# Gated-delta stage: where the fill products stand between the levels of a blocked triangular inversion

## The chip, the cores and the metric

One Trainium2 chip, one of its cores. The metric is the device time of one execution in microseconds; the time before is the median of three runs. The engines are TensorE (PE; its weight loads are PEld), VectorE (DVE), ScalarE (ACT), GpSimd (POOL), and the queue that issues loads (SP). Each engine works through its own instructions in order; semaphores order them against each other.

## The reference, cut to what matters

One layer of a hybrid backbone over 512 latent and 128 context tokens: adaLN, an input projection, a gated DeltaNet branch and a Hyena branch, an output projection, and a 16-expert mixture. The change touches the DeltaNet branch only, which is, for 4 heads of 128 in two scan directions:

```python
def chunk_gated_delta(q, k, v, g, beta, s0):
    # S_t = a_t (I - b_t k_t k_t^T) S_{t-1} + b_t k_t v_t^T,  o_t = S_t^T q_t
    gc = jnp.cumsum(g, -1)
    decay = jnp.exp(jnp.where(incl, gc[..., :, None] - gc[..., None, :], -jnp.inf))
    kb = k * beta[..., None]
    lower = jnp.where(strict, einsum('bhncd,bhnsd->bhncs', kb, k) * decay, 0.0)
    rhs = jnp.concatenate([v * beta[..., None], kb * jnp.exp(gc)[..., None]], -1)
    sol = triangular_solve(eye + lower, rhs, left_side=True, lower=True, unit_diagonal=True)
    u, w = sol[..., :dv], sol[..., dv:]
    a_intra = einsum('bhncd,bhnsd->bhncs', q, k) * decay
    def step(s, xs):                       # lax.scan over the chunks
        v_new = ui - wi @ s
        o = (qi * exp(gi)) @ s + ai @ v_new
        s = s * exp(gl) + (ki * exp(gl - gi)).T @ v_new
```

## The kernel before, in words

The stage runs over NT = 5 tiles of 128 tokens (p = 0 to 4); the kernel's chunk is a whole tile. The two directions (r = 1 and r = 0, always in this order, R_ORDER) walk the tiles of the latent tokens from opposite ends, and the fifth tile is the context. Each direction has four banks of PSUM, bank[4r] to bank[4r+3]. All matmuls have one line, L680, a helper (transposes have their own, L595 and L601).

The inverse of (identity + lower triangle) is built by doubling. minus_L (VectorE, L1795) makes minus the triangle from the key products KK and the decays; turn_L (TensorE) turns its 64 x 64 blocks; blend 0 (VectorE, L1828, copy_predicated under a mask) starts the inverse from the identity that ScalarE has written (identity, L1276). Levels 1 to 5 (lev; FINAL is 6) then double the block size within the two halves of 64:

- W: per head and half one small product, triangle by inverse, into bank[4r]; ScalarE copies it to dW (copy_W, L1300).
- MMU: two small products per head and half with dW, into bank[4r+1] and bank[4r+2]; then the blend (VectorE) takes the blocks of this level into the inverse and its transpose, which the next level's W reads.

Level 6 joins the halves: a last W, its copy, the product U (dW by inverse), VectorE's copy of U (L1878) and ScalarE's copies of the blocks that stand (L1324). Then V (inverse by right-hand side), the scaling of V on ScalarE (VN, L1346), the outputs with the state's update (three products a head), and outputs on VectorE (L1806, L1809, L1818).

Between W and MMU of a level stand the fills, full-array work of the same tile, one kind a level, direction 0 one level behind direction 1 (LAG): query_key, turn_values (only for the pairs in V_TILES), turn_keys, keys_on_state, and next_R, the decay product of the next tile. They go through bank[4r+3], each read by VectorE or ScalarE before the next: masked_product (L1838), values (L1308), scaled_keys (L1315), less_predicted (X, L1850), state_decay (L1281), log_decays (L1787), decays (L1273). The key products KK of the next tile are issued after the last W, into bank[4r+1]. Waits are on counts: every engine's steps have names, and tables (PES, ACTS, DVES) turn a name into the count of its semaphore. Around the tile's end the order on TensorE is: last W, KK(1), KK(0), next_R(0), U, V(1), V(0), turn_L(1), outputs(1), turn_L(0), outputs(0).

## Time and profile before

| what | value |
|---|---|
| median of 3 runs | 1417.43 us (1416.23 to 1421.99) |
| the profiled execution | 1416.94 us, its span 1415.0 us |
| TensorE busy | 1320.7 us, 93% |
| VectorE, ScalarE, GpSimd busy | 557.3 (39%), 242.6 (17%), 135.5 us (10%) |
| the delta stage | about 325 to 512 us of the span |

A share of busy time is a mean over stages with different limits; what matters for this change is the stage itself. A timeline row gives the start, the duration, the engine, the line, the operation, what it writes and reads, how many instructions of one kind in a row are merged, and in brackets how long the engine stood idle before it and what ended that.

### The profile page before, as it was taken

The page shows a single profiled execution, that of the slowest core. Times are in us where ns is not written, and L with a number is a line of the kernel's source. Part 1 is how long each engine was busy: PE and PEld are TensorE (multiplying, and loading weights), DVE is VectorE, ACT ScalarE, POOL GpSimd, SP SyncE. Part 2 cuts the span into 40 slices and gives each one's busy share as a digit, 9 for nine tenths or more (in the row PEclk, how much of TensorE's full clock was granted, in tenths as well). Part 3 has the DMA queues.
Part 4 walks back from the last instruction along what each step waited for, and adds up shares of the span by engine and source line. Part 5 has one row for each costly group of instructions (what it writes and reads, how often), then busy time and mean ns, then how long its engine had stood idle before and what let it go on. Part 6 is the DMA issues. An engine that isn't in the chain of part 4 may idle for free.

```text
span 1415.0 us, 24147 instructions
## 1 busy us (share of the span) xinstructions
PE 1320.7 (93%) x10748; PEld 718.3 (51%) x10748; DVE 557.3 (39%) x1182; ACT 242.6 (17%) x496; POOL 135.5 (10%) x113
## 2 busy tenths in 40 slices
PE   6999999998888889999999977999999999999992
PEld 2455554656877765666764433443444444434430
DVE  6223236635555534533324674222423222222205
ACT  4311213144433422100100030000000000000001
POOL 0000000000000000000000010113222222223132
PEclk9999999999999999999999987999999999999996
DMA  9831204212000003310154079999999999999976
GB/s 382 372 119 63 102 39 153 67 58 71 2 3 3 3 16 134 134 60 0 60 178 164 30 284 348 393 400 397 394 400 401 401 384 404 401 402 400 418 299 163
DMA packets 32291, 300.79 MB, mean 213 GB/s; under 512 B 4251, under 2 KB 7451, under 8 KB 15676
## 3 DMA queue, kind: packets, MB, share of 16 engines
q1 hardware_dynamic: 21308, 272.51, 48.1%
q0 software_dynamic: 7760, 17.31, 5.0%
q10 hardware_dynamic: 3120, 9.44, 1.7%
q8 instruction: 85, 1.39, 0.4%
q14 instruction: 18, 0.15, 0.0%
HBM read 282.98 MB, written 17.83 MB: 213 GB/s over the span
## 4 chain that ended last, share of the span: by engine, by line
PE 84%; DMA 6%; DVE 6%; ACT 2%; issue 1%; SPq 0%; DVEq 0%; ACTq 0%
PE bank L680 81%; DMA front<-w_e_up_dram 2%; DMA front<-w_e_down_dram 2%; DVE front L1828 1%; PE bank L1104 1%; DVE stats L2217 0%; PE bank L601 0%; DMA y_dram<-front,misc 0%; DVE front L1787 0%; ACT front L1276 0%; ACT front L1346 0%; DMA front<-u_dram,misc 0%; DMA hbuf<-y_dram 0%; DVE misc L2083 0%; ACT front L1181 0%
## 5 line engine op out<-in xcount | busy, mean ns | idle before, releaser
L680 PE MATMUL bank<-front,ring 128*128 128x128 f32 (+3 forms) x1416 | 401.9, 443 | 4.7 <-DVE front L1818 1.8
L680 PE MATMUL bank<-ring,front 128*32 128x256 f32 (+3 forms) x2640 | 351.8, 459 | 4.6 <-DVE front L2137 2.3
L680 PEld LDWEIGHTS bank<-front,ring 128*128 128x128 f32 (+1 forms) x1416 | 223.6, 189 | 183.1 <-issue 160.8
L680 PE MATMUL bank<-front 128*32 128x256 f32 (+4 forms) x3040 | 291.7, 361 | 19.5 <-DVE front L1828 13.1
L680 PEld LDWEIGHTS bank<-ring,front 128*32 128x32 f32 (+3 forms) x2640 | 152.4, 126 | 197.7 <-issue 162.2
L680 PEld LDWEIGHTS bank<-front 128*32 128x32 f32 (+3 forms) x3040 | 166.1, 136 | 131.4 <-issue 77.3
L680 PE MATMUL bank<-hbuf,front 128*32 128x256 f32 (+3 forms) x736 | 109.3, 432 | 0.0
L1479 POOL DMA_INDIRECT y_dram<-front,misc x64 | 82.7, 1292 | 151.3 <-DVE front L2186 136.7
L2149 DVE STREAM_TRANSPOSE front<-front 32x256 f32<-32x256 f32 x180 | 78.2, 434 | 15.8 <-DMA front<-u_dram,misc 10.6
L1453 POOL DMA_DIRECT2D u_dram<-front x5 | 2.9, 572 | 827.7 <-DVE front L2018 827.7
L680 PEld LDWEIGHTS bank<-hbuf,front 128*32 128x32 f32 (+2 forms) x736 | 57.5, 140 | 47.9 <-issue 31.5
L1631 DVE SCALAR_TENSOR_TENSOR front<-bank,pk,front 128x511 f32<-128x511 f32 x64 | 32.2, 545 | 101.2 <-ACT front L1201 100.6
L1828 DVE COPY_PREDICATED front<-ck,bank 128x512 f32<-128x512 uint32 x60 | 40.7, 723 | 64.4 <-PE bank L680 64.4
L1890 DVE TENSOR_TENSOR front<-bank,front 128x320 f32<-128x320 f32 x56 | 27.5, 491 | 68.4 <-PE bank L680 68.1
L1413 ACT ACTIVATE front<-bank 128x512 f32<-128x512 f32 x16 | 9.6, 598 | 257.0 <-PE bank L680 257.0
L2167 DVE TENSOR_TENSOR front<-bank,front 128x512 f32<-128x512 f32 x16 | 11.1, 692 | 105.6 <-issue 86.3
L2180 DVE SCALAR_TENSOR_TENSOR front<-bank,misc 128x512 f32<-128x512 f32 x16 | 12.0, 752 | 102.3 <-PE bank L680 102.3
L1419 ACT ACTIVATE front<-bank 128x256 f32<-128x256 f32 x16 | 6.2, 385 | 206.4 <-PE bank L680 206.4
L1381 ACT ACTIVATE front<-front 128x320 f32<-128x320 f32 x32 | 15.0, 470 | 149.5 <-DVE front L1890 149.5
L2160 DVE COPY front<-bank 128x256 f32<-128x256 f32 x16 | 6.8, 425 | 78.7 <-PE bank L1106 78.7
L1472 POOL DMA_INDIRECT y_dram<-front,misc x16 | 24.9, 1557 | 131.2 <-DVE front L2180 131.2
L680 PE MATMUL bank<-misc,front 64*64 64x64 f32 (+1 forms) x832 | 35.4, 224 | 2.2 <-ACT front L1346 2.2
(305 smaller groups left out, 973.5 us busy)
## 6 DMA issues: line engine op xcount, KB each, us to landing
ring<-w_e_down_dram SPq DMA_DIRECT2D x18, 2048.0 KB, 26.4
ring<-w_e_gate_dram SPq DMA_DIRECT2D x16, 2048.0 KB, 26.2
ring<-w_e_up_dram SPq DMA_DIRECT2D x16, 2048.0 KB, 24.4
front<-w_e_gate_dram SPq DMA_DIRECT2D x12, 2048.0 KB, 26.6
front<-w_e_up_dram SPq DMA_DIRECT2D x12, 2048.0 KB, 26.4
ring<-w_in_dram SPq DMA_DIRECT2D x11, 2048.0 KB, 8.1
front<-w_e_down_dram SPq DMA_DIRECT2D x11, 2048.0 KB, 29.7
ring<-w_mod_dram SPq DMA_DIRECT2D x10, 2048.0 KB, 13.4
```

The lines of the kernel that those rows point to most:

```text
L680: return pe.matmul(out, lhsT, rhs, start=(k == 0), stop=(k == n - 1))
L1104: pe.transpose(bank[6][:, P * j:P * j + P], hd[:, P * j:P * j + P], ident)
L1381: A(c[i][j], c[i][j], ACT.Sigmoid).then_inc(sem("zg"), 1)
L1413: A(sil, bank[0][:, :], ACT.Silu).then_inc(sem("sil_s"), 1)
L1472: pool.indirect_dma_start(y_halves, bass.IndirectOffsetOnAxis(ap=add_row[:, 0, e:e + 1], axis=0), ys, None, compute_op=ALU.add).then_inc(s ...
L1479: pool.indirect_dma_start(y_quarters, bass.IndirectOffsetOnAxis(ap=prompt_add[:, q, e:e + 1], axis=0), ysc[lanes, :], None, compute_op=ALU ...
L1631: cs_.add(V.scalar_tensor_tensor(out, bank[b][:, o[0] - shift:o[1] - shift], w[:, tap_:tap_ + 1], out, ALU.mult, ALU.add))
L1828: return V.copy_predicated(dMU[r], m, both.rearrange("p w (h c) -> p w h c", h=HEADS))
L1890: sums.add(V.tensor_tensor(out, a, b, ALU.add))
L2149: V.transpose(dst[32 * q:32 * q + 32, :, :], src[:, :, q, :]).then_inc(sem("x_turned"), 1)
L2167: V.tensor_tensor(hd, bank[1][:, :], sil, ALU.mult).then_inc(sem("hid_s"), 1)
L2180: V.scalar_tensor_tensor(ys, bank[7][:, :], aff[:, 0, e:e + 1], g2s, ALU.mult, ALU.mult).then_inc(sem("ys"), 1)
```

## The change

- A level's fills stand behind its MMU products, not between W and MMU, and both directions' fill of one kind stands in the same level: query_key in level 1, turn_keys in 2, keys_on_state in 3 (turn_values in 3 and keys_on_state in 4 for the pairs in V_TILES). The keys are turned before the values.
- next_R(1) stands in level 4 and next_R(0) in level 5; in the first two tiles (LATE) next_R(1) in level 5 and next_R(0) after the last W, as before.
- KK of the next tile goes into the unused upper halves of bank[4r] (heads 0 and 1, issued behind level 5) and bank[4r+1] (heads 2 and 3, behind the last W). U goes into bank[4r+1], all heads of one direction before the other, not alternating.
- Both turn_L stand ahead of both outputs.
- ScalarE: scaled_keys and state_decay move to earlier levels, the copies of the standing blocks of direction 1 go ahead of the last copy_W, and identity stands behind VN.
- VectorE: masked_product of both directions after level 1, decayed_query after level 2, less_predicted after 3 or 4, log_decays after levels 4 and 5 (LATE: log_decays(0) still behind U's copies).

No matmul is added or left out. The diff, without the tables of step names:

```diff
@@ -511,8 +511,11 @@
         def decay_bank(p, r):
             return bank[5 if (p, r) == (0, 0) else 4 * r + 3]
 
-        def key_bank(p, r):
-            return bank[(6, 4)[r] if p == 0 else 4 * r + 1]
+        def key_area(p, r, hh):
+            if p == 0:
+                return bank[(6, 4)[r]][:, P * hh:P * hh + P]
+            at = HB * HEADS + P * (hh % 2)
+            return bank[4 * r + hh // 2][:, at:at + P]
 
...
@@ -545,9 +548,12 @@
                 in_heads(decay_bank(p, r), lambda hh, o: mm(o, gcol[:, 4 * r + hh:4 * r + hh + 1].to_broadcast([P, P]), tri[r])) \
                     .then_inc(sem(f"dn_R{r}"), 1)
 
-            def issue_KK(p, r):
+            def issue_KK(p, r, two=None):
                 at = P * TILE[r][p]
-                in_heads(key_bank(p, r), lambda hh, o: mm(o, kT[:, hh, at:at + P], kT[:, hh, at:at + P])).then_inc(sem(f"dn_KK{r}"), 1)
+                for hh in range(HEADS) if two is None else range(2 * two, 2 * two + 2):
+                    i = mm(key_area(p, r, hh), kT[:, hh, at:at + P], kT[:, hh, at:at + P])
+                if two != 0:
+                    i.then_inc(sem(f"dn_KK{r}"), 1)
 
             return issue_R, issue_KK
 
@@ -589,29 +595,55 @@
                     heads(r, 3, lambda hh, o: mm(o, tile(p, r, kT, hh), tile(p, r, qT, hh))).then_inc(sem(f"dn_pe{r}"), 1)
 
                 def turn_values(r):
-                    if (p, r) in V_TILES:
-                        dve_step(pe, p, r, "AT")
-                        pe.wait_ge(sem("qkv_act"), 12)
-                        heads(r, 3, lambda hh, o: pe.transpose(o, tile(p, r, vT, hh), ident)).then_inc(sem("vtok_mm"), 1)
+                    pe.wait_ge(sem(f"dn_kd{r}"), HEADS * (p + 1))
+                    pe.wait_ge(sem("qkv_act"), 12)
+                    heads(r, 3, lambda hh, o: pe.transpose(o, tile(p, r, vT, hh), ident)).then_inc(sem("vtok_mm"), 1)
 
                 def turn_keys(r):
                     dve_step(pe, p, r, "AT")
-                    if (p, r) in V_TILES:
-                        pe.wait_ge(sem("vtok"), HEADS * (V_TILES.index((p, r)) + 1))
                     heads(r, 3, lambda hh, o: pe.transpose(o, tile(p, r, kT, hh), ident)).then_inc(sem(f"dn_pe{r}"), 1)
 
                 def keys_on_state(r):
                     if p == 0:
                         pe.wait_ge(sem("state_in"), 32)
-                    pe.wait_ge(sem(f"dn_kd{r}"), HEADS * (p + 1))
+                    if (p, r) in V_TILES:
+                        pe.wait_ge(sem("vtok"), HEADS * (V_TILES.index((p, r)) + 1))
+                    else:
+                        pe.wait_ge(sem(f"dn_kd{r}"), HEADS * (p + 1))
                     heads(r, 3, lambda hh, o: mm(o, tile(p, r, kT, hh), state[r][:, hh, :])).then_inc(sem(f"dn_pe{r}"), 1)
 
                 def next_R(r):
-                    dve_step(pe, p, r, "X")
                     if p + 1 < NT:
+                        dve_step(pe, p, r, "X")
                         issue_R(p + 1, r)
 
-                in_turn = (query_key, turn_values, turn_keys, keys_on_state, next_R)
+                def first_fill(lev):
+                    if lev == 1:
+                        query_key(1)
+                    elif lev == 2:
+                        turn_keys(1)
+                    elif lev == 3:
+                        turn_values(1) if (p, 1) in V_TILES else keys_on_state(1)
+                    elif lev == 4 and (p, 1) in V_TILES:
+                        keys_on_state(1)
+                    elif lev == 5 and p not in LATE:
+                        next_R(0)
+
+                def second_fill(lev):
+                    if lev == 1:
+                        query_key(0)
+                    elif lev == 2:
+                        turn_keys(0)
+                    elif lev == 3:
+                        turn_values(0) if (p, 0) in V_TILES else keys_on_state(0)
+                    elif lev == 4 and (p, 0) in V_TILES:
+                        keys_on_state(0)
+                    if lev == (5 if p in LATE else 4):
+                        next_R(1)
+                    if lev == 5 and p + 1 < NT:
+                        for r in R_ORDER:
+                            issue_KK(p + 1, r, 0)
+
                 for lev in range(1, FINAL):
                     for r in R_ORDER:
                         dve_step(pe, p, r, f"B{lev - 1}")
@@ -619,9 +651,6 @@
                             for half, other in (halves, halves[::-1]):
                                 i = mm(bank[4 * r][other, HB * hh:HB * hh + HB], dLnT[r][half, hh, half], dMh[r][half, hh, :])
                         i.then_inc(sem(f"dn_pe{r}"), 1)
-                    if lev > 1:
-                        in_turn[lev - 2](0)
-                    in_turn[lev - 1](1)
                     for r in R_ORDER:
                         if lev == 1 and p:
                             pe.wait_ge(sem(f"dn_o{r}"), 5 * p)
@@ -632,6 +661,8 @@
                                 mm(bank[4 * r + 1][half, at], dUh[r][other, hh, :], dW[r][other, hh, :])
                                 i = mm(bank[4 * r + 2][other, at], dW[r][other, hh, :], dUh[r][other, hh, :])
                         i.then_inc(sem(f"dn_pe{r}"), 1)
+                    first_fill(lev)
+                    second_fill(lev)
                 for r in R_ORDER:
                     dve_step(pe, p, r, f"B{FINAL - 1}")
                 for hh in range(HEADS):
@@ -642,23 +673,24 @@
                             i.then_inc(sem(f"dn_pe{r}"), 1)
                 if p + 1 < NT:
                     for r in R_ORDER:
-                        issue_KK(p + 1, r)
-                next_R(0)
+                        issue_KK(p + 1, r, 1)
+                if p in LATE:
+                    next_R(0)
                 for r in R_ORDER:
+                    a = halves[r]
                     act_step(pe, p, r, f"W{FINAL}")
-                for hh in range(HEADS):
-                    for r in R_ORDER:
-                        a = halves[r]
-                        i = mm(bank[4 * r][a, HB * (HEADS + hh):HB * (HEADS + hh) + HB], dW[r][a, hh, :], dUh[r][a, hh, :])
-                        if hh == HEADS - 1:
-                            i.then_inc(sem(f"dn_pe{r}"), 1)
+                    for hh in range(HEADS):
+                        i = mm(bank[4 * r + 1][a, HB * hh:HB * hh + HB], dW[r][a, hh, :], dUh[r][a, hh, :])
+                    i.then_inc(sem(f"dn_pe{r}"), 1)
                 for r in R_ORDER:
                     dve_step(pe, p, r, "U")
                     act_step(pe, p, r, "UD")
                     heads(r, 2, lambda hh, o: mm(o, dU[r][:, hh, :], dX[r][:, hh, :])).then_inc(sem(f"dn_pe{r}"), 1)
+                if p + 1 < NT:
+                    for r in R_ORDER:
+                        turn_L(p + 1, r)
                 for r in R_ORDER:
                     if p + 1 < NT:
-                        turn_L(p + 1, r)
                         act_step(pe, p, r, "EG")
                         pe.wait_ge(sem(f"dn_E{r}"), HEADS * (p + 2))
                     act_step(pe, p, r, "VN")
@@ -1314,36 +1346,54 @@
                         x = 8 * TILE[r][p] + 4 * r + hh
                         A(dKD[r][:, hh, :], bank[4 * r + 3][:, P * hh:P * hh + P], ACT.Copy, scale=d_edk[:, x:x + 1]).then_inc(sem(f"dn_kd{r}"), 1)
 
-                for lev in range(1, LEVELS):
+                def own_blocks(r):
+                    dve_step(act, p, r, f"B{FINAL - 1}")
+                    for half, other in (halves, halves[::-1]):
+                        A(dU[r][half, :, half], dUh[r][other, :, :], ACT.Copy).then_inc(sem(f"dn_act{r}"), 1)
+
+                def next_decay(r):
+                    if p + 1 < NT:
+                        state_decay(p + 1, r)
+
+                for lev in range(1, FINAL):
+                    if lev == 5 and p not in LATE:
+                        next_decay(1)
                     for r in R_ORDER:
                         copy_W(r, lev)
-                    if lev == FINAL:
-                        for r in R_ORDER:
-                            dve_step(act, p, r, f"B{FINAL - 1}")
-                            for half, other in (halves, halves[::-1]):
-                                A(dU[r][half, :, half], dUh[r][other, :, :], ACT.Copy).then_inc(sem(f"dn_act{r}"), 1)
                     if lev == 1 and p == 0:
                         silu(CONV - 1)
-                    if lev == 2:
+                    elif lev == 2:
+                        scaled_keys(1)
+                        if (p, 0) in V_TILES:
+                            scaled_keys(0)
+                    elif lev == 3:
+                        if (p, 0) not in V_TILES:
+                            scaled_keys(0)
                         values(1)
-                    elif lev == 3:
+                    elif lev == 4:
                         values(0)
-                        scaled_keys(1)
-                    elif lev == 4:
-                        scaled_keys(0)
-                    elif lev > 4 and p + 1 < NT:
-                        state_decay(p + 1, 6 - lev)
+                    elif lev == 5 and p not in LATE:
+                        next_decay(0)
+                own_blocks(1)
+                if p in LATE:
+                    next_decay(1)
+                for r in R_ORDER:
+                    copy_W(r, FINAL)
+                if p in LATE:
+                    next_decay(0)
+                own_blocks(0)
                 if p + 1 < NT:
                     for r in R_ORDER:
                         decays(p + 1, r)
-                    for r in R_ORDER:
-                        dve_step(act, p, r, "U")
-                        identity(r)
                 for r in R_ORDER:
                     pe_step(act, p, r, "V")
                     for hh in range(HEADS):
                         x = 8 * TILE[r][p] + 4 * r + hh
                         A(dVN[r][:, hh, :], bank[4 * r + 2][:, P * hh:P * hh + P], ACT.Copy, scale=d_beta[:, x:x + 1]).then_inc(sem(f"dn_act{r}"), 1)
+                if p + 1 < NT:
+                    for r in R_ORDER:
+                        dve_step(act, p, r, "U")
+                        identity(r)
             for r in range(2):
                 act.wait_ge(sem(f"dn_o{r}"), 5 * NT)
                 act.dma_start(O[2 + r].rearrange("h k v -> k h v"), state[r]).then_inc(sem("out_done"), 16)
@@ -1792,7 +1842,7 @@
                 dve.wait_ge(sem(f"dn_D{r}"), p + 1)
                 dve.wait_ge(sem(f"dn_KK{r}"), p + 1)
                 for hh in range(HEADS):
-                    pre_LT[r].add(V.scalar_tensor_tensor(dLnT[r][:, hh, :], key_bank(p, r)[:, P * hh:P * hh + P],
+                    pre_LT[r].add(V.scalar_tensor_tensor(dLnT[r][:, hh, :], key_area(p, r, hh),
                                                          d_negbeta[:, x(p, r, hh):x(p, r, hh) + 1], dD[r][:, hh, :], ALU.mult, ALU.mult))
 
             def outputs(p, r):
@@ -1861,24 +1911,32 @@
                 if p:
                     for r in R_ORDER:
                         outputs(p - 1, r)
-                in_turn = (masked_product, decayed_query, lambda r: None, less_predicted)
                 for lev in range(1, FINAL):
                     for r in R_ORDER:
                         pe_step(dve, p, r, f"MMU{lev}")
                         ds[r].settle()
                         ds[r].add(blend(r, lev, 1))
+                    if lev == 1:
+                        for r in R_ORDER:
+                            masked_product(r)
+                    if lev == 2:
+                        for r in R_ORDER:
+                            decayed_query(r)
                     for r in R_ORDER:
-                        if lev > LAG[r] and lev - LAG[r] < 5:
-                            in_turn[lev - 1 - LAG[r]](r)
-                if p + 1 < NT:
-                    log_decays(p + 1, 1)
+                        if lev == (4 if (p, r) in V_TILES else 3):
+                            less_predicted(r)
+                    if p + 1 < NT and lev == (5 if p in LATE else 4):
+                        log_decays(p + 1, 1)
+                if p + 1 < NT and p not in LATE:
+                    log_decays(p + 1, 0)
                 for r in R_ORDER:
                     pe_step(dve, p, r, f"MU{FINAL}")
                     a, z = halves[r], halves[1 - r]
-                    ds[r].add(V.tensor_copy(dU[r][a, :, z], bank[4 * r][a, HB * HEADS:2 * HB * HEADS].rearrange("p (h c) -> p h c", h=HEADS)))
+                    ds[r].add(V.tensor_copy(dU[r][a, :, z], bank[4 * r + 1][a, 0:HB * HEADS].rearrange("p (h c) -> p h c", h=HEADS)))
                     assert ds[r].n == DVE_N * (p + 1) + 1, (ds[r].n, DVE_N)
                 if p + 1 < NT:
-                    log_decays(p + 1, 0)
+                    if p in LATE:
+                        log_decays(p + 1, 0)
                     for r in R_ORDER:
                         minus_L(p + 1, r)
             for r in R_ORDER:
@@ -2247,35 +2305,48 @@
 V_TILES = ((0, 1), (0, 0), (1, 1), (1, 0), (4, 1))
...
+LATE = (0, 1)
...
```

## Rows read from the trace of the kernel before

**Rows 1.** The page, busy time of each engine.
```profile
PE 1320.7 (93%) x10748; PEld 718.3 (51%) x10748; DVE 557.3 (39%) x1182; ACT 242.6 (17%) x496; POOL 135.5 (10%) x113
```

**Rows 2.** Windows: length, busy PE, PEld, DVE, ACT, POOL, clock, DMA share, GB/s.
```profile
325.00:512.00 187.00, 158.72 (x3553) 143.74 (x3551) 100.47 (x243) 77.22 (x210) 0.00 (x0) 0.98 0.04 14
500.00:505.00 5.00, 4.51 (x36) 4.28 (x37) 0.84 (x2) 3.08 (x10) 0.00 (x0) 0.66 0.01 3
```

**Rows 3.** Timeline of one level of the third tile, engine by engine.
```profile
408.47 0.13 PEld L680 LDWEIGHTS bank<-front,misc 64*64 64x64 f32 x1
...
410.01 1.29 PE L680 MATMUL bank<-front 64*64 64x64 f32 x32 [0.38 <-DVE front L1828]
411.23 1.16 PE L680 MATMUL bank<-hbuf,front 128*128 128x128 f32 x8
412.32 0.27 PE L680 MATMUL bank<-misc,front 64*64 64x64 f32 x1
...
412.43 0.22 PE L680 MATMUL bank<-misc,front 64*64 64x64 f32 x1
...
413.87 0.27 PE L680 MATMUL bank<-front 64*64 64x64 f32 x2 [0.38 <-DVE front L1828]
...
409.23 1.34 DVE L1828 COPY_PREDICATED front<-ck,bank 128x512 f32<-128x512 uint32 x2 [1.10 <-PE bank L680]
...
410.74 0.38 ACT L1300 ACTIVATE misc<-bank 128x256 f32<-128x256 f32 x1 [2.86 <-PE bank L680]
411.35 0.39 ACT L1300 ACTIVATE misc<-bank 128x256 f32<-128x256 f32 x1 [0.22 <-PE bank L680]
```

**Rows 4.** Timeline of TensorE, end of the third tile (first of each group).
```profile
424.68 0.27 PE L680 MATMUL bank<-misc,front 64*64 64x64 f32 x1
...
426.92 2.66 PE L680 MATMUL bank<-front 64*64 64x64 f32 x32 [1.08 <-DVE front L1828]
...
430.40 0.68 PE L680 MATMUL bank<-front,misc 64*64 64x64 f32 x16
431.60 2.05 PE L680 MATMUL bank<-front 128*128 128x128 f32 x16 [0.51 <-DVE front L1878]
434.11 0.27 PE L680 MATMUL bank<-ck,front 64*64 64x64 f32 x1 [0.46 <-DVE front L1795]
...
435.91 2.92 PE L680 MATMUL bank<-front 128*128 128x128 f32 x24 [1.11 <-ACT front L1346]
438.76 0.27 PE L680 MATMUL bank<-ck,front 64*64 64x64 f32 x1
...
439.38 0.71 PE L680 MATMUL bank<-front 128*128 128x128 f32 x4
```

**Rows 5.** Timeline of VectorE and ScalarE, same stretch.
```profile
431.12 0.87 DVE L1878 COPY front<-bank 64x256 f32<-64x256 f32 x2 [2.31 <-PE bank L680]
431.92 1.11 DVE L1787 SCALAR_TENSOR_TENSOR front<-bank,dec,ck 128x128 f32<-128x128 f32 x4
432.95 2.14 DVE L1795 SCALAR_TENSOR_TENSOR front<-bank,dec,front 128x128 f32<-128x128 f32 x8
...
434.65 2.16 ACT L1346 ACTIVATE front<-bank,dec 128x128 f32<-128x128 f32 x8
```

**Rows 6.** Timeline: value turn (second tile), scaled keys (third), blend (fourth).
```profile
378.69 0.66 PE L595 MATMUL bank<-ck,hbuf 128*128 128x128 f32 x4 [0.49 <-DVE front L1838]
...
415.78 1.14 ACT L1315 ACTIVATE front<-bank,dec 128x128 f32<-128x128 f32 x4 [0.20 <-PE bank L601]
...
445.19 1.34 DVE L1828 COPY_PREDICATED front<-ck,bank 128x512 f32<-128x512 uint32 x2 [1.10 <-PE bank L680]
```

**Rows 7.** Timeline of the last tile's end.
```profile
500.00 0.68 PE L680 MATMUL bank<-front,misc 64*64 64x64 f32 x16 [0.93 <-ACT misc L1300]
...
499.08 0.78 ACT L1300 ACTIVATE misc<-bank 64x256 f32<-64x256 f32 x2 [3.51 <-PE bank L680]
```

**Rows 8.** Waits of the load queue, longest: total, times, longest.
```profile
SPq L435 <- PE bank L680: 697.7, 16, 226.7
```

More of the change, by code:

```diff
@@ L2249, with pe_steps, act_steps, dve_steps @@
 FINAL = LEVELS - 1
[L2250 removed]
 R_ORDER = (1, 0)
 LAG = {1: 0, 0: 1}
[L2255 to L2266 removed]
+LATE = (0, 1)
+def pe_steps(p, r):
+    keys = 4 if (p, r) in V_TILES else 3
+    out = []
+    for lev in range(1, FINAL):
+        fill = [("QK", 1)] * (lev == 1) + [("KT", 1)] * (lev == 2) + [("KS", 1)] * (lev == keys)
+        out += [(f"W{lev}", 1), (f"MMU{lev}", 1), *fill]
+    return steps(*out, (f"W{FINAL}", 1), (f"MU{FINAL}", 1), ("V", 1), ("LN", 1), ("OS", 1))
+PES = [[pe_steps(p, r)[0] for r in range(2)] for p in range(5)]
+PE_N = pe_steps(0, 0)[1]
+def act_steps(p, r):
+    decay_at = {(True, 1): "UD", (True, 0): f"W{FINAL}", (False, 1): f"W{FINAL - 2}", (False, 0): f"W{FINAL - 1}"}[p in LATE, r]
+    out = []
+    for name, n in [(f"W{lev}", 1) for lev in range(1, FINAL)] + ([("UD", 2), (f"W{FINAL}", 1)] if r else [(f"W{FINAL}", 1), ("UD", 2)]):
+        out += [(name, n)] + [("EG", 1)] * (name == decay_at)
+    return steps(*out, ("VN", HEADS), ("INIT", 1))
+ACTS = [[act_steps(p, r)[0] for r in range(2)] for p in range(5)]
 ACT_N = FINAL + 4 + HEADS
[L2270 removed]
+def dve_steps(p, r):
+    keys = 4 if (p, r) in V_TILES else 3
     out = [("B0", 1)]
     for lev in range(1, FINAL):
[L2273 removed]
+        out += [(f"B{lev}", 1)] + [("AT", 1)] * (lev == 1) + [("QG", 1)] * (lev == 2) + [("X", HEADS)] * (lev == keys)
     return steps(*out, ("U", 1))
[L2277 to L2278 removed]
+DVES = [[dve_steps(p, r)[0] for r in range(2)] for p in range(5)]
+DVE_N = dve_steps(0, 0)[1]
 TILE = ((0, 1, 2, 3, 4), (3, 2, 1, 0, 4))
```

23 lines of the change are left out of this document (4 added, 19 removed).

## The prediction

> **What bounds the kernel now.** The page's first section comes first: TensorE is busy 93% of the span [rows 1], so a change can only pay where TensorE is idle. The windows then say where that is in the delta stage: from 325 to 512 us it is busy 158.72 of 187.00 us, with DMA at 0.04 [rows 2]. So 28 us of idle TensorE is the most that this stage could ever give, and no transfer paces it. 0.5% of the median is 7.1 us, about what a measurement of this kernel can tell from no change, so a quarter of that idle time decides.
>
> The timeline of one level of the third tile says what the idle time is. W runs 32 matmul records in 1.29 us; ScalarE starts copying W of direction 1 0.73 us after it began, and that of direction 0 0.61 us later; the fill (here q·k of direction 0) runs from 411.23 to 412.32 and covers those copies; the second products (MMU) follow, then their blend on VectorE; and the next W starts at 413.87, after 0.38 us idle with VectorE named [rows 3]. The blend is what nothing covers. Levels 1 to 4 each end in that wait; level 5 ends in 1.08 us, because direction 0's W shares one loop with direction 1's and waits for both blends; then come 0.51 for U's copy, 0.46 for minus_L, and 1.11 for ScalarE's value scaling VN [rows 4]. That is 4.7 us in a tile of 36 us (blend at 409.23, the like one at 445.19 [rows 3, 6]).
>
> **The change part by part.** All times are counted from the start of the step named, in the third tile, whose rows are shown.
>
> *Fills behind the second products.* Before, a level takes 3.86 us (410.01 to 413.87), of which the fill holds 1.09; W, MMU and the wait hold 2.77 [rows 3]. After, the blend lies under the fill, and the ScalarE copy loses its cover. W of direction 1 starts at 0, its copy at 0.73, and runs 0.38; from the end of a copy to the matmul that waits for it is 0.14 (499.86 to 500.00) [rows 7]; so MMU(1) starts at 1.25. Direction 0's copy is 0.61 later, so MMU(0) starts at 1.86. An MMU of one direction has as many records on the same four array corners as turning one triangle, which takes 0.62 with the change of shape behind it [rows 4]; that change is 0.12 (W's 32 records would let a like one follow at 1.10, the full-array fill starts at 1.22 [rows 3]); so 0.50. The fill starts at 1.86 + 0.50 + 0.12 = 2.48. The shortest fills, two key turns or one decay product, last about 1 us, so the next W could start at 3.5; its blend starts 0.76 after MMU(1) (the load at 408.47, the blend at 409.23), takes 0.7 and is over by 2.7: no wait. 2.77 - 2.48 = 0.29 gained a level, not 0.38: 0.15 of copy is uncovered. Bounds: 0.37 if the second copy follows at W's own 0.55 (half of 32 records at (1.29 - 0.22) / 31), 0.15 if the lag is twice as long.
>
> *The level before the last.* MMU of level 5 to the last W takes 2.24 us (424.68 to 426.92) against 1.55 in the levels before (412.32 to 413.87) [rows 3, 4]. The next tile's decay product R(0) and half of its key products now lie there, 16 records at the 0.11 of the outputs (24 in 2.92), so 1.8 us, so the longer wait goes too: 0.29 + 0.69 = 0.98. Those products are moved, not added: U followed them before (430.40) and follows the other half now, 1.8 us after W, when its ScalarE copies (0.78 for both [rows 7]) are done. In all the levels give 4 x 0.29 + 0.98 = 2.14.
>
> *U by direction.* Before, the eight small products of both directions alternate between two corners of the array, 16 records in 0.68 us [rows 4], so 0.06 a record on each corner with both going. Now each direction runs alone on its corner. At that pace a direction takes 0.5 and the two 1.0, which is hidden: V waits for VectorE's copy of direction 1's U, and starts 1.20 after U both ways (430.40 to 431.60). The other bound is the full-array cadence, 24 records in 2.92, so 0.11: 0.88 a direction, which puts V off by 0.4. I take the first, because W's two corners keep 0.07 each with a fresh weight every time, and this is the same shape.
>
> *Turning both triangles ahead of the outputs.* Before: U at 430.40, first output at 435.91, second triangle at 438.76, second output at 439.38: 8.98 from U to the second output [rows 4]. VectorE did U's copies, then log_decays(0), then minus_L; ScalarE did decays and identity ahead of VN [rows 5]. After, log_decays(0) is done a level earlier and identity comes last. Then: U's copies start at 0.72 and the second ends at about 1.66; minus_L(1) 1.66 to 2.70, minus_L(0) from 2.70, and the triangle that waits for it starts 1.16 after it began (432.95 to 434.11), so at 3.86. V ends at 3.0, triangle (1) runs to 3.7, triangle (0) 3.86 to 4.48, a stall of 0.2. VN(1) starts when V(1) is done, at 2.3, and releases its output 1.26 later (434.65 to 435.91), at 3.6: hidden. Output(1) runs 4.48 to 7.13 (2.85 before, with one change of shape of 0.2 gone), so U to second output is 7.13: 1.85 gained. Identity now ends behind VN, and the blend that needs it stands ahead of the first W, which waits for both outputs, 5 us later: nothing, and under 0.6 us if VN ran late by all of that.
>
> *First two tiles (LATE).* They turn values too, so log_decays(0) stays behind U's copies: minus_L is 1.03 later and the U part gives 0.82. On ScalarE both directions' scaled keys (two times 1.14 [rows 6]) now stand in front of level 3's copies: done 0.69 + 2.28 = 2.97 after the key turns began (0.69 for the first turn to release ScalarE, an estimate from the 0.66 of a value turn), while the copy would be wanted at 1.81 (two turns 1.08, W 0.73), so 1.16 is lost. The 0.49 us wait of the value turn for the masked product [rows 6] goes. 2.14 + 0.49 - 1.16 + 0.82 = 2.29 each.
>
> *Third and fourth tile:* 2.14 + 1.85 = 3.99 each. *Last tile:* nothing of a next tile to move, so 4 x 0.29, less 0.1 for U: 1.0; the waits of 1.08 and 0.93 at its end stay [rows 7].
>
> Sum: 2 x 2.29 + 2 x 3.99 + 1.0 = 13.6 us. The profiled execution took 1416.94, 0.5 us below the median: 1403.3 by the one, 1403.8 by the other; I give 1403.5.
>
> **Does it reach the end?** After the stage the chain goes on with TensorE. The load queue's long waits are for TensorE (L435, 697.7 us in 16 waits [rows 8]): weights are loaded when a product frees their place, so an earlier end moves the loads with it.
>
> **The rivals.**
> *The wait moves to ScalarE.* In the third and fourth tile two copies each now start just in time behind other ScalarE work: level 3's copy is wanted at 1.81 after the key turns and the scaled keys end at 1.83, and level 5's stands behind state_decay, which ends 1.7 after its product began against a copy wanted at 1.73. If each slips by 0.5, that is 2 x 2 x 0.5 = 2.0 us, and with the low bound of the 24 levels (24 x 0.14 = 3.4) and U's 0.4 a tile (2.0) the gain is 13.6 - 7.4 = 6.2: 1411. For it: ScalarE is in order. Against: no ScalarE stage is long here, it is busy 77 of 187 us [rows 2].
> *It is hidden.* If the expert weights paced everything from their first load on, the end would not move: 1417. Against: the queue's waits above.
> *Slower: U alone on a corner can't load weights under its matmuls.* A small weight load shows 0.13 and a small matmul 0.22 [rows 3]; end to end that is 0.35 a record, 2.8 a direction, V 5.7 after U instead of 1.2: 4.5 a tile, 22.6 in all, so +9.0: 1426. It decides from 0.24 a record on. Against: the full-array outputs in the same rows of the array run at 0.11.
> The Trainium skill states a rule of this kind: "TensorE: Matmul & The Clock Gate", Part 3 (what overlaps and what doesn't) says that weight loads overlap running matmuls only when their row group differs, and U of one direction now stays in one row group. By that rule taken strictly the time would be this rival's 1426. The trace doesn't bear it out strictly: on the full array, where row groups cannot differ, a record follows each 0.11 us [rows 4].
> Beside these, the clock: its mean was 0.66 at 500 to 505, so partly the lower level of 1.2 GHz, behind TensorE pauses [rows 2]. Those pauses are outside the parts that change much, so I carry +-1 us for it.
>
> **How the numbers follow.** Forecast, a gain of 8 to 17: 0.70. ScalarE wait: 0.16, half of it still over 7.1 us. Hidden: 0.05. Slower: 0.09, of which 0.06 for U and 0.03 for a clock that falls inside the tiles. The upper bound of the gain, with 0.37 in 24 levels (+1.9) and the last tile's V at full clock (+1), is 16.5, and with the runs' spread 1399 is its end. The other end is the ScalarE rival's 1411 and a microsecond: 1412; outside are hidden, slower and 0.05 of the rest. Faster by over 0.5%: 0.70 + 0.08 = 0.78; within: 0.08 + 0.05 = 0.13; slower: 0.09.
>
> **What would show it.** Right: periods of blend to blend falling by about 2.3 in the first two tiles and from 36.0 to about 32 in the next two; the waits for L1828 gone, and in their place about 0.15 per level for the W copy; the second triangle right behind the first. Wrong: U's eight records of a direction taking over 1 us; waits of 0.5 or more for the W copy at levels 3 and 5 of the third tile; a stage shortened with an expert stage that is longer by as much.

## The result and the profile after

The changed kernel takes 1397.11 us (median of 4 runs, 1396.14 to 1398.44) against 1417.22 us for the kernel before beside it (4 runs, 1416.23 to 1421.99): a ratio of 0.9852, 95% interval 0.9828 to 0.9876. It is faster, by 20.1 us where 13.6 were forecast, and lies 2 us below the low end of the range. The profiled execution took 1397.38 us, its span 1395.4 us, so the span is 19.6 us shorter.

The page of the changed kernel, busy time of each engine: the same 10748 matmuls [rows 1], TensorE 5 us less busy.

```profile
PE 1315.7 (94%) x10748; PEld 716.4 (51%) x10748; DVE 560.9 (40%) x1182; ACT 241.4 (17%) x496; POOL 135.6 (10%) x113
```

Windows of the changed kernel (columns as in [rows 2]): the delta stage, five microseconds at the end of its last tile, and the stretch that follows the stage.

```profile
325.00:492.50 167.50, 155.45 (x3556) 142.59 (x3554) 103.84 (x243) 76.05 (x210) 0.00 (x0) 0.99 0.05 16
480.00:485.00 5.00, 3.81 (x48) 3.37 (x48) 1.05 (x3) 3.19 (x11) 0.00 (x0) 1.00 0.00 0
492.50:800.00 307.50, 306.60 (x1059) 178.54 (x1060) 131.68 (x222) 31.41 (x60) 2.33 (x4) 1.00 0.24 91
```

The stretch that follows, in the kernel before, 19.5 us later:

```profile
512.00:819.50 307.50, 306.60 (x1059) 178.50 (x1060) 131.56 (x222) 31.42 (x60) 2.33 (x4) 1.00 0.24 91
```

The same products in the same time, TensorE 306.60 us busy in both: what the stage gains reaches the end whole. In the stage TensorE's idle time falls from 28.3 us [rows 2] to 12.05 us (167.50 - 155.45), which is 16.2 of the 19.5; the other 3.3 is busy time: W's records span 1.15 us in a level where they spanned 1.29 [rows 3], and the last tile's end has another clock. It is 1.00 at the end of the last tile, where it was 0.66 [rows 2].

Tile by tile, in the profiled executions, counted on VectorE from one tile's copy of direction 0's outputs to the next (the first tile from the stage's first blend):

| tile | before | after | gain | forecast |
|---|---|---|---|---|
| first | 40.00 | 36.47 | 3.53 | 2.29 |
| second | 37.40 | 34.04 | 3.36 | 2.29 |
| third | 35.96 | 31.18 | 4.78 | 3.99 |
| fourth | 35.96 | 31.19 | 4.77 | 3.99 |
| last | 31.81 | 28.36 | 3.45 | 1.0 |
| stage | 181.13 | 161.24 | 19.89 | 13.56 |

Timeline of the changed kernel, one level of the third tile: TensorE and its weight loads, then ScalarE and VectorE. It answers to [rows 3].

```profile
404.37 1.15 PE L712 MATMUL bank<-front 64*64 64x64 f32 x32
405.53 0.13 PEld L712 LDWEIGHTS bank<-misc,front 64*64 64x64 f32 x1 [0.15 <-ACT misc L1332]
...
406.62 1.09 PE L604 MATMUL bank<-ck,front 128*128 128x128 f32 x8
407.65 1.15 PE L712 MATMUL bank<-front 64*64 64x64 f32 x32
...
405.10 0.85 ACT L1332 ACTIVATE misc<-bank 128x256 f32<-128x256 f32 x2 [3.64 <-PE bank L712]
...
406.30 1.35 DVE L1878 COPY_PREDICATED front<-ck,bank 128x512 f32<-128x512 uint32 x2 [1.13 <-PE bank L712]
```

A level is W (404.37), MMU (405.53), the fill (406.62), the next W (407.65): 3.28 us, of which the fill holds 1.03, so 2.25 for the rest against 2.77 [rows 3]. The blend (406.30 to 407.65) lies under the fill, and no W waits for it. The wait for ScalarE's copy is there, 0.15 us, and it stands at the weight load of the first MMU: in the matmul rows it doesn't show, since W's last matmuls still run. The two copies follow each other without a pause, two in 0.85 us, where they stood 0.61 apart [rows 3]. They start 0.46 apart now (each takes 0.38 to 0.39), and MMU(0) finds its copy done.

The end of the third tile, TensorE, then ScalarE. It answers to [rows 4, 5].

```profile
421.17 0.96 PE L712 MATMUL bank<-front,misc 64*64 64x64 f32 x16
422.36 2.05 PE L712 MATMUL bank<-front 128*128 128x128 f32 x16 [0.23 <-DVE front L1935]
424.34 0.27 PE L712 MATMUL bank<-ck,front 64*64 64x64 f32 x1
...
425.50 6.70 PE L712 MATMUL bank<-front 128*128 128x128 f32 x80
...
423.56 2.17 ACT L1392 ACTIVATE front<-bank,dec 128x128 f32<-128x128 f32 x8 [0.54 <-PE bank L712]
425.57 1.21 ACT L1308 ACTIVATE front<-ck 128x512 f32<-128x512 f32 x2
```

U takes 0.96 us, by direction, and V follows 1.19 us after U began (1.20 before). Both triangles are turned from 424.34 on and the outputs run from 425.50 without a wait; identity (L1308) ends behind VN, under the outputs.

Second tile, TensorE and ScalarE at level 3, and the end of the last tile, TensorE:

```profile
373.60 1.15 PE L712 MATMUL bank<-front 64*64 64x64 f32 x32
375.77 0.27 PE L712 MATMUL bank<-misc,front 64*64 64x64 f32 x1 [1.02 <-ACT misc L1332]
...
373.27 2.17 ACT L1347 ACTIVATE front<-bank,dec 128x128 f32<-128x128 f32 x8 [1.38 <-PE bank L604]
375.28 0.71 ACT L1332 ACTIVATE misc<-bank 128x256 f32<-128x256 f32 x2
...
480.35 0.68 PE L712 MATMUL bank<-front 64*64 64x64 f32 x16 [1.08 <-DVE front L1878]
481.46 1.08 PE L712 MATMUL bank<-front,misc 64*64 64x64 f32 x16 [0.43 <-ACT misc L1332]
482.66 2.05 PE L712 MATMUL bank<-front 128*128 128x128 f32 x16
```

In the second tile the copies of level 3 start only when both directions' scaled keys (L1347, 2.17 us) are through, and TensorE stands 1.02 us: the loss that the forecast has as 1.16. In the last tile the first wait (1.08) stayed and the second fell from 0.93 [rows 7] to 0.43.

What TensorE waited for in the changed kernel, whole stage (releaser: us in total, times, longest):

```profile
PEld bank L712 <- ACT misc L1332: 5.7, 21, 1.2
...
PE bank L712 <- ACT misc L1332: 2.5, 3, 1.0
...
PE bank L712 <- DVE front L1878: 1.5, 2, 1.1
```

Before, the same view held this row for the blend; now 2 waits are left, of 1.5 us. The wait for ScalarE's copies shows 21 times at the weight loads and only 3 times at the matmuls.

```profile
PE bank L680 <- DVE front L1828: 13.1, 25, 1.1
```

### The profile page after: what moved, and what is told of

Its sections match the earlier page's. It is cut to its first block, busy times and chain, and to the rows that moved or that the text cites. A ratio compares the mean times of both kernels' runs of the same rounds, so it can differ in the third digit from the quotient of the medians.

```text
span 1395.4 us, 24136 instructions
## 1 busy us (share of the span) xinstructions
PE 1315.7 (94%) x10748; PEld 716.4 (51%) x10748; DVE 560.9 (40%) x1182; ACT 241.4 (17%) x496; POOL 135.6 (10%) x113
## 4 chain that ended last, share of the span: by engine, by line
PE 86%; DMA 5%; DVE 5%; ACT 2%; issue 1%; SPq 0%; DVEq 0%; ACTq 0%
PE bank L712 84%; DMA front<-w_e_down_dram 3%; DMA ring<-w_e_down_dram 2%; PE bank L1136 1%; DVE stats L2275 0%; DMA y_dram<-front,misc 0%; ACT front L1347 0%; PE bank L604 0%; DVE front L1845 0%; DMA front<-u_dram,misc 0%; ACT front L1213 0%; DVE misc L2141 0%; PE bank L775 0%; DVE hbuf L2281 0%; DMA hbuf<-y_dram 0%
## 5 line engine op out<-in xcount | busy, mean ns | idle before, releaser
L712 PE MATMUL bank<-front 128*32 128x256 f32 (+4 forms) x3040 | 287.7, 362 | 5.0 <-DMA front<-w_e_down_dram 2.1
L1529 POOL DMA_INDIRECT y_dram<-front,misc x64 | 82.7, 1292 | 152.7 <-DVE front L2244 138.1
L712 PE MATMUL bank<-front,misc 64*64 64x64 f32 (+1 forms) x912 | 39.0, 238 | 0.4 <-ACT misc L1332 0.4
```

The source lines that it names most:

```text
L712: return pe.matmul(out, lhsT, rhs, start=(k == 0), stop=(k == n - 1))
L1529: pool.indirect_dma_start(y_quarters, bass.IndirectOffsetOnAxis(ap=prompt_add[:, q, e:e + 1], axis=0), ysc[lanes, :], None, compute_op=ALU ...
```

## The experiments

All start from the changed kernel (e6 from e5), and each was timed in rounds against the kernel before. The theory, A in the expectations: the gain is what the forecast says it is, with terms sized too small. A level gains 0.52, since ScalarE's copies follow at their own pace once no W waits for its blend; the last tile gains its clock besides; the order at the tile's end and the steps of LATE are worth what their rows say. The rivals, which differ by run, stand in the expectations. Stage and tile times are counted as in the table above.

**e1, the fills back between W and MMU**, with each level's fill of both directions (the next decay and key products stay behind MMU):

```diff
+                    first_fill(lev)
+                    second_fill(lev)
                     for r in R_ORDER:
                         if lev == 1 and p:
...
                         i.then_inc(sem(f"dn_pe{r}"), 1)
-                    first_fill(lev)
-                    second_fill(lev)
+                    next_fill(lev)
```

> The changed kernel with the query-key, key-turn, value-turn and state products put back between W and the second products of their level; the products of the next tile stay behind the second products. Theory A (the copy of W costs nothing behind a W that does not wait for blends, so a level without its fill fell from 2.77 to 2.25 us): each of the 13 moved levels above the first costs 0.52 again, the two copies stand 0.61 apart again instead of 0.42, 1402.5 to 1406. Theory B (the forecast's size, 0.29 a level, the rest of the surprise lies elsewhere): 1401 at most. Theory C (fewer changes of shape did it): no change of shape is added here, so 1397.

Measured: 1408.20 us, ratio 0.9931 (0.9914 to 0.9947), stage 172.02, so 10.78 of the 19.89 are gone. Timeline of one level of its third tile, TensorE and ScalarE:

```profile
409.44 1.29 PE L715 MATMUL bank<-front 64*64 64x64 f32 x32 [0.38 <-DVE front L1881]
410.67 1.21 PE L604 MATMUL bank<-ck,front 128*128 128x128 f32 x8
413.36 1.82 PE L715 MATMUL bank<-front 64*64 64x64 f32 x35 [0.39 <-DVE front L1881]
...
410.17 0.38 ACT L1335 ACTIVATE misc<-bank 128x256 f32<-128x256 f32 x1 [3.75 <-PE bank L715]
410.78 0.38 ACT L1335 ACTIVATE misc<-bank 128x256 f32<-128x256 f32 x1 [0.23 <-PE bank L715]
```

The level is 3.92 again, 2.78 without its fill of 1.14: 0.53 more than after. The wait of 0.38 for the blend is back, and with it the copies' distance of 0.61: ScalarE waits 0.23 for W of direction 0, which waits for its own blend. So the 0.61 belongs to the blends, not to the copies (after the change they stand 0.46 apart; the expectation's 0.42 is half of the 0.85 that both take). The total is above what A gave: with both directions' fills in one level, the fills now meet ScalarE's work on the fill ahead of them (one wait of 0.4 to 0.5 in each of the first four tiles, 0.9 in the last, 2.7 in all); the kernel before had no such wait for ScalarE at its fills. So between 8 and 11 of the 19.9 us are the place of the fills. The profiled execution took 1413.31, 5 us more than the median; of the 16.0 by which its span is longer than after, 5.2 lie outside the stage, and no run explains them.

**e2, each triangle turned ahead of its own outputs, as before:**

```diff
-                if p + 1 < NT:
-                    for r in R_ORDER:
-                        turn_L(p + 1, r)
                 for r in R_ORDER:
                     if p + 1 < NT:
+                        turn_L(p + 1, r)
                         act_step(pe, p, r, "EG")
```

> The changed kernel with the second triangle turned between the two outputs again; decays and identity stay where the change put them. Theory A (what shortened the way from U to the second output is that the decays and the identity left it, the order of the triangles itself is worth 0.3 us a tile at most either way): 1396 to 1398.5, third and fourth tile within 0.3 of 31.2. Theory B (the order of the triangles is the gain): 1.2 us or more in each of four tiles, 1402 or more.

Measured: 1396.91 us, ratio 0.9851 (0.9835 to 0.9868), no difference in the total; stage 161.73, 0.3 us more in the third and the fourth tile and none in the others. The order of the triangles is by itself worth next to nothing.

**e3, the LATE order in the first four tiles** (next_R(0) after the last W, log_decays(0) behind U's copies):

```diff
-LATE = (0, 1)
+LATE = (0, 1, 2, 3)
```

> The changed kernel with the third and fourth tile in LATE too: their next decay products a level later and direction 0's log_decays behind the copies of U. Theory A (log_decays behind U makes minus_L, and with it the triangles, 1.03 us late, as in the first two tiles): 1.0 to 1.4 us in each of these two tiles, 1399 to 1400. Theory B (it is hidden under V): 1397.

Measured: 1399.80 us, ratio 0.9872 (0.9856 to 0.9889); the third and the fourth tile 32.62 each, 1.44 more. TensorE at the end of the third:

```profile
422.81 0.96 PE L712 MATMUL bank<-front,misc 64*64 64x64 f32 x16
...
426.53 0.27 PE L712 MATMUL bank<-ck,front 64*64 64x64 f32 x1 [0.47 <-DVE front L1845]
...
427.56 0.27 PE L712 MATMUL bank<-ck,front 64*64 64x64 f32 x1 [0.34 <-DVE front L1845]
428.19 2.05 PE L712 MATMUL bank<-front 128*128 128x128 f32 x16
```

Both triangles wait for minus_L, which stands behind log_decays on VectorE: 0.81 of idle time. From U to the first output (422.81 to 428.19) it is 5.37 against 4.33, so 1.04 of the 1.44 and what A named. The other 0.40 lies ahead of U: with next_R(0) there again, the last W to U takes 2.59 against 1.70, and the levels, which have one fill less, take 0.49 less.

**e4, the tile's end as before**: e2, and identity ahead of VN on ScalarE (it waits for the copies of the standing blocks besides).

```diff
+                if p + 1 < NT:
+                    for r in R_ORDER:
+                        dve_step(act, p, r, "U")
+                        act_step(act, p, r, "UD")
+                        identity(r)
                 for r in R_ORDER:
                     pe_step(act, p, r, "V")
...
-                if p + 1 < NT:
-                    for r in R_ORDER:
-                        dve_step(act, p, r, "U")
-                        identity(r)
```

> The changed kernel with the second triangle between the outputs and the identity ahead of the value scaling on ScalarE, as before the change; the decays stay early. Theory A (the identity waits for both copies of U and takes 1.2 us, so the first output starts about 0.5 us later than with the triangles apart alone): 0.3 to 0.8 us in each of four tiles, 1398 to 1400.5. Theory B (identity fits into the wait for V): as the run with the triangles apart. If both together cost 1.2 us or more a tile, the order of the tail was the gain after all.

Measured: 1399.72 us, ratio 0.9876 (0.986 to 0.9893), stage 164.05: 2.81 more, 0.82, 0.93, 0.53, 0.52 in the tiles and nothing in the last. TensorE and ScalarE at the end of the third tile:

```profile
426.70 2.92 PE L710 MATMUL bank<-front 128*128 128x128 f32 x24 [0.20 <-ACT front L1395]
...
424.38 1.15 ACT L1306 ACTIVATE front<-ck 128x512 f32<-128x512 f32 x2
425.43 2.15 ACT L1395 ACTIVATE front<-bank,dec 128x128 f32<-128x128 f32 x8
```

VN (L1395) now starts behind identity and the outputs wait for it. With e2's share taken out, identity's place is worth 2.3 us of the stage: 0.80 and 1.04 in the first two tiles, 0.24 in the third and the fourth, where log_decays(0) and the decays behind it come a level earlier and VN follows 1.60 after V (3.05 before [rows 4, 5]).

**e5, scaled_keys(0) behind level 3's copies in every tile:**

```diff
                         scaled_keys(1)
-                        if (p, 0) in V_TILES:
-                            scaled_keys(0)
                     elif lev == 3:
-                        if (p, 0) not in V_TILES:
-                            scaled_keys(0)
+                        scaled_keys(0)
                         values(1)
```

> The changed kernel with direction 0's scaled keys behind level 3's copies of W in the first two tiles too, as in the others. Theory A (the 1.02 us wait of level 3 in these tiles is those keys in ScalarE's queue ahead of the copies): the wait goes, direction 0's value turn waits up to 0.3 in its place, 0.7 to 1.0 us a tile, 1395.0 to 1396.0. Theory B (the scaled keys are wanted by then, the wait only changes its place): 1397.

Measured: 1394.91 us, ratio 0.9838 (0.9817 to 0.9859); stage 159.18, 2.06 less than after, all of it in the first two tiles (1.06 and 1.00), the upper end of what A gave or a little over it. Second tile, TensorE and ScalarE:

```profile
372.35 1.15 PE L712 MATMUL bank<-front 64*64 64x64 f32 x32
374.61 1.09 PE L600 MATMUL bank<-ck,hbuf 128*128 128x128 f32 x8
...
372.02 1.14 ACT L1347 ACTIVATE front<-bank,dec 128x128 f32<-128x128 f32 x4 [1.37 <-PE bank L604]
373.08 0.85 ACT L1332 ACTIVATE misc<-bank 128x256 f32<-128x256 f32 x2
373.83 1.13 ACT L1347 ACTIVATE front<-bank,dec 128x128 f32<-128x128 f32 x4
```

From W to the value turn is 2.26, as in the other tiles: the copies stand between the two scaled keys, and the 1.02 is gone. The value turn of direction 0, which waits for direction 0's scaled keys, finds them in time.

**e6, e5 with no tile LATE:**

```diff
-LATE = (0, 1)
+LATE = ()
```

> The run with the keys behind the copies, and LATE empty, so that the first two tiles issue their next decay products and direction 0's log_decays as early as the others. Theory A (log_decays behind U costs these tiles 1.0 us each, as it did when the others were made late): 0.5 to 1.0 us less a tile, 1393.5 to 1395. Theory B (level 4 of these tiles holds the state products already, so the decay product waits for less_predicted and, through state_decay, holds up level 5's copies; the first tile also has a table load of 1.28 there): no faster than the run it is built on.

Measured: 1394.30 us, ratio 0.9836 (0.9813 to 0.9858); stage 157.98, 1.20 less than e5 (0.76 in the first tile, 0.45 in the second). It is the fastest of the study, 23 us below the kernel before. The step from e5 is 0.6 us in the medians, inside the spread of the runs (1392.88 to 1396.78); only the tile times, of one execution each, show it.

**e7, U's products alternate between the directions, as before** (it waits for both copies first):

```diff
                 for r in R_ORDER:
-                    a = halves[r]
                     act_step(pe, p, r, f"W{FINAL}")
-                    for hh in range(HEADS):
+                for hh in range(HEADS):
+                    for r in R_ORDER:
+                        a = halves[r]
...
```

> The changed kernel with U's products alternating between the directions again, in the place and the bank that the change gave them. Theory A (U by direction is hidden under VectorE's copy of U, and V starts 1.2 us after U either way): within 0.1 us a tile, 1396.5 to 1397.7. Theory B (a direction alone on its corner is on the path): 0.3 us or more a tile faster, 1395.6 or less.

Measured: 1397.46 us, ratio 0.9855 (0.9836 to 0.9874); the second to the fourth tile as after (34.04, 31.19, 31.18), the last 29.74, 1.38 more, which neither theory had, and the first 35.60, 0.87 less. The total does not tell: its four runs go from 1396.57 to 1400.35. TensorE in the third and in the last tile, and the window of the last:

```profile
423.13 0.68 PE L714 MATMUL bank<-front,misc 64*64 64x64 f32 x16
424.32 1.94 PE L714 MATMUL bank<-front 128*128 128x128 f32 x15 [0.52 <-DVE front L1937]
...
482.31 0.68 PE L714 MATMUL bank<-front 64*64 64x64 f32 x16 [1.08 <-DVE front L1880]
483.92 0.68 PE L714 MATMUL bank<-front,misc 64*64 64x64 f32 x16 [0.93 <-ACT misc L1334]
```
```profile
484.00:489.00 5.00, 4.51 (x37) 4.38 (x38) 0.84 (x2) 2.09 (x8) 0.00 (x0) 0.66 0.00 0
```

In the third tile U is shorter, 0.68 against 0.96, and V still follows 1.19 after it: the order of U is hidden there. In the last tile the pause of 0.93 is back and the mean clock of what follows is 0.66, both as in the kernel before. The first tile's 0.87 comes from its start, where it is 1.20 ahead by level 2, not from U. At the start of the stage TensorE waits 2.59 us for VectorE in all ten traces, and the clock falls behind that wait in nine of them, but not in this one (after, then e7):

```profile
331.00:336.00 5.00, 4.69 (x95) 4.58 (x96) 2.23 (x4) 1.38 (x3) 0.00 (x0) 0.66 0.45 190
...
331.00:337.00 6.00, 4.09 (x137) 3.77 (x138) 4.15 (x8) 2.73 (x5) 0.00 (x0) 1.00 0.74 311
```

**e8, a longer pause ahead of the last tile's U, nothing else:**

```diff
                 if p in LATE:
                     next_R(0)
+                if p == NT - 1:
+                    act_step(pe, p, 0, "UD")
```

> The changed kernel with a longer pause of TensorE in the last tile: U waits for the copies of direction 0's standing blocks too, which puts off U by about 1.3 us, so the pauses there are longer than the kernel before had. Theory A (the pauses at that place took the clock to 1.2 GHz in the kernel before and their shortening kept it at 2.4): granted clock under 1 behind the pause, V(1) about 2 us instead of 1.2, 2.0 to 2.4 us in all. Theory B (the clock holds): 1.3 us.

Measured: 1398.91 us, ratio 0.9875 (0.9853 to 0.9897); the last tile 30.67, 2.31 more. TensorE at its end, and the window after the pause:

```profile
480.47 0.68 PE L714 MATMUL bank<-front 64*64 64x64 f32 x16 [1.08 <-DVE front L1880]
482.86 0.96 PE L714 MATMUL bank<-front,misc 64*64 64x64 f32 x16 [1.71 <-ACT front L1354]
```
```profile
484.00:487.00 3.00, 2.94 (x17) 2.94 (x18) 0.42 (x2) 1.14 (x4) 0.00 (x0) 0.63 0.00 0
```

The pause itself is 1.28 longer (1.71 against 0.43); the other 1.03 is the clock, 0.63 in the window behind it, so partly the lower level of 1.2 GHz. U by direction is kept here, so the lower clock does not need the alternation of e7.

## Why the prediction was right in kind and too small

The sign, the mechanism and most steps held; the gain is 6.3 us above the sum in the trace (19.89 against 13.56).

*The failed step* is in the part on the fills: "Direction 0's copy is 0.61 later". With it MMU(0) was to start at 1.86 from W and the fill at 2.48, so 0.29 was to be gained a level. Measured: MMU(1) at 1.16, the fill at 2.25, and 0.52 gained. The 0.61 was how far apart the two blends let W start: e1 brings the blend's wait back, and with it the 0.61 and ScalarE's 0.23 of waiting for W. With both blends long done, W's 32 records run in one go, the copies start 0.46 apart, and MMU(0) follows MMU(1) without a wait, so the two MMUs and the change of shape (from 64 x 64 to full-array products) take 1.09 (405.53 to 406.62) where 0.61 + 0.62 were summed: 0.14 of the miss. The other 0.09 is the lag: the first copy ends at 405.48 (405.10 + 0.38) and the load that waits for it starts 0.05 later, not 0.14. The uncovered 0.15 came out as said, but as a load's wait. The trace of before had the row that would have told: at level 1, where neither W waits for a blend, ScalarE's copies already stood together.

```profile
407.03 0.85 ACT L1300 ACTIVATE misc<-bank 128x256 f32<-128x256 f32 x2 [6.18 <-PE bank L680]
```

That term was small for each level and stood 24 times in the sum. With what hangs on it, the levels of a tile (from the first W to the last, without the fills) gave 2.86 in the third where 2.14 were forecast, 2.42 against 1.47 in the second, 1.88 against 1.16 in the last. If the first goes by the second and the fourth by the third, that is 2 x 0.72 + 2 x 0.95 + 0.72 = 4.1 of the 6.3. The upper bound of 0.37 a level was too low as well, so the range missed; its pace of 0.55 was read from W's 1.29, which holds the same wait for the second blend (without it W takes 1.15).

Level 1 stayed behind, with 0.12 in the third tile, and the rows say why (changed kernel, TensorE, then VectorE):

```profile
401.10 0.13 PEld L712 LDWEIGHTS bank<-misc,front 64*64 64x64 f32 x1 [0.22 <-issue]
...
401.76 0.27 PE L712 MATMUL bank<-misc,front 64*64 64x64 f32 x1
...
400.59 1.11 DVE L1868 SCALAR_TENSOR_TENSOR front<-front,dec,bank 128x128 f32<-128x128 f32 x4
```

In level 1 an MMU also waits for VectorE's outputs of the tile before. For direction 0 their last part, the state's update, ends at 401.70; MMU(0) starts 0.06 later, and 0.63 behind MMU(1) where the next level has 0.52. The second and the fourth tile show the same, and in the last, whose state is only cleared, MMU(0) follows without a pause. That is 0.16 of the 0.25 by which level 1 is longer than the next; the other 0.09 is the lag from the copy, 0.14 here as the forecast had it.

*The last tile* (3.45 against 1.0) is the second miss. From the last W to U took 0.49 less, because U of direction 1 waits for its own copy alone (e7 brings the 0.93 back), where the sum had U by direction at a loss of 0.1; and from V to the outputs 0.92 less, since the clock held. The sum had these pauses as unchanged and the clock as +-1 us. That the two hang together is likely but rests on one execution of each kernel: the clock fell in the three traces whose second pause is 0.93 or longer (before, e7, e8) and in none of the seven with 0.43. At the stage's start the same pause brought the lower clock in nine traces and not in the tenth, so the length of a pause does not settle it alone, and part of this 0.92 may be luck.

*What held.* U to the second output gained 1.86 in the third tile (1.85 forecast) and 0.83 in the second (0.82). In the third that is partly luck: V ran to 3.18 after U where the sum had 3.0, the first output came at 4.33 where it had 4.48, and the second 2.78 later where it had 2.65, and these errors cancel. The level before the last gained 1.20 in the third tile (0.98). The loss at scaled keys was 1.02 (1.16), and e5 takes it out alone, with the gain that its row named. That U by direction is hidden in the tiles with a next one: e7. That the stage's gain reaches the end: the windows.

*The part on the triangles* was right in its total and rests less on the turns than its heading says: e2, 0.3 us in two tiles. log_decays(0) a level earlier, with the next decay products, is worth 1.44 a tile (e3), identity behind VN 0.80 and 1.04 in the first two tiles and 0.24 in the next two (e4 less e2).

*The rivals.* ScalarE's wait shows where it was summed, in the first two tiles, and not at levels 3 and 5 of the third: of the changed kernel's three long waits for a copy (2.5 us) two, of about 1.0, lie in the first two tiles and one, of 0.43, in the last. The slower case is out: the two directions of U, one after the other and each on its own corner of the array, ran 16 records in 0.96 us in the third tile and in 1.08 in the last, there 0.06 a record after the tail of 0.22, far under the 0.24 from which it was to decide. So the rule of the Trainium skill ("TensorE: Matmul & The Clock Gate", Part 3, what overlaps and what doesn't), that weight loads overlap running matmuls only when their row group differs, doesn't hold in its strict form for these 64 x 64 products: eight in a row in one row group followed each other at that 0.06, less than the 0.13 of a load [rows 3].

What stays open: when a pause of TensorE brings the lower clock and when not, and so how much of the last tile's gain would be there in every execution.

## What to carry to other kernels

The distance between two instructions in a trace belongs to what each of them waited for; before it goes into a sum as a pace, look for a row where neither waits, because a change that takes the wait away takes the distance too. Put work that needs nothing behind the step whose consumer is the slowest (here the blend, 1.35 us, not the copy, 0.85 us), and then look at what the program has queued ahead of the short copies on their engine: e5 moves one call and gives 2 us. A pause that can't be filled costs twice where the clock falls behind it (1.28 and 1.03 us in e8).

## What the runs showed of the hardware

- TensorE's clock in the last tile: with idle times of 1.08 and 0.43 us, the second ending 1.1 us after the first, the granted clock stayed at 1.00; with 1.08 and 0.93 (kernel before, e7) its mean in the next 5 us was 0.66, and with 1.08 and 1.71 (e8) 0.63 in 3 us. It cost about 1 us each time. A single idle time of 1.81 at the stage's end left the clock at 1.00 in all ten traces; one of 2.59 at its start was followed by the lower level in nine (mean 0.66 over 5 us) and not in e7 (1.00).
- A wait of the first product of a row of small ones stands at its weight load (0.15 us) and is missing from the matmul's row, since the matmuls ahead still run for their 0.22.
- From the end of a ScalarE copy to the weight load that waits for it took 0.05 us in levels 2 to 5. Where the program waits for another semaphore ahead of the one that decides, it took 0.11, and 0.14 to the matmul: at level 1, and at U in e7 and in the kernel before, the row that the forecast took its 0.14 from [rows 7].
